# Modulation tiles moved between stages, and the retention's q/k, v and gate projections made of three passes of split operands

### Which function is being tuned?

```python
# first block
h = _rmsnorm(x, g_mix[l])
rq, rk, rv, rg, nq, nk, nv, xq, gate_logits = jnp.split(h @ w_in[l], split_points, axis=-1)
y_ret = _retention_branch(rq, rk, rv, rg, ret_decay_fwd[l], ret_decay_bwd[l], ret_norm_gain[l], w_ret_o[l])
y_na = _neighbourhood_attention(nq, nk, nv, na_rpb[l]) @ w_na_o[l]
y_xa = _memory_cross_attention(xq, _rmsnorm(mem, g_mem[l]), w_mem_kv[l]) @ w_xa_o[l]
g_ret, g_na, g_xa = jnp.split(jax.nn.sigmoid(gate_logits), N_BRANCHES, axis=-1)
x = x + (g_ret * y_ret + g_na * y_na + g_xa * y_xa) @ w_out[l]
# second block, each of two layers; c_ctx likewise
mod = (silu_c @ w_ada[l] + b_ada[l])[:, None, :]
```

### What was edited?

The 96 modulation tiles are spread over four stages, 32 in `ret_out`, 24 in `na_in`, 20 in `na_out` and 20 in `xa_out`. `ret_qk`, `ret_v0`, `ret_v1` and `ret_gate` are made of split operands: the normed tokens are split once (high by ScalarE, low by VectorE) and the 24 halves of weights one by one (high by ScalarE, low by GpSimd, three halves in flight). The first two q tiles take all their high products ahead of their low ones. The values go through k in the outer loop and token tiles in the inner. A ring slot of these 12 chunks is free when its low parts are made. Behind the gate, VectorE adds the two parts of the tokens together again for the stages that follow. The cosine products of k's rotation go from GpSimd to VectorE.

```diff
+RET_OUT, NA_IN, NA_OUT, XA_OUT = range(4)
+def ada_pattern(number):
+    if number in (RET_OUT, NA_IN):
+        return (KT if number == RET_OUT else 6) * [True, False, True, False, False, False]
+    return 4 * [True, False, True, False, True, False, False, False]
+def ada_tiles(number, m=None):
+    steps = [KT * [4], 12 * [2], 4 * [2, 3], 4 * [2, 3]]
...
+        def ret_high_act(act, q):
+            c, a = q // 2, (q % 2) * HALF * P
+            act.wait_ge(loaded[c % RING], 16 * (c // RING + 1))
+            if q >= SPLITS and q - SPLITS not in range(RET_GATE - SPLITS, RET_GATE):
+                act.wait_ge(*ret_used(q - SPLITS))
+            nc.scalar.activation(ret_parts(q)[0], ring[:, c % RING, a:a + HALF * P], ACT.Copy).then_inc(ret_high_split, 1)
+        def ret_low_pool(pool, q):
+            c, a = q // 2, (q % 2) * HALF * P
+            high, low = ret_parts(q)
+            pool.wait_ge(ret_high_split, q + 1)
+            nc.gpsimd.tensor_tensor(low, ring[:, c % RING, a:a + HALF * P], high.bitcast(F32), ALU.subtract)\
+                .then_inc(ret_low_split, 1)
+        def ret_product(pe, bank, q, k, part, start, stop):
+            high, low = (w[:, k * P:(k + 1) * P] for w in ret_parts(q))
+            if part == "high":
+                pe.matmul(ps[:, bank, :], high, h_round[:, k, 0:SEQ], start=start, stop=False)
+                return pe.matmul(ps[:, bank, :], low, h_round[:, k, 0:SEQ], start=False, stop=stop)
+            return pe.matmul(ps[:, bank, :], high, first_low[:, k, :], start=start, stop=stop)
...
+        def ret_values_pe(pe, tag, q0, bank, between=None):
+            for j in range(4):
+                q = q0 + j
+                if between:
+                    between(j)
+                pe.wait_ge(ret_low_split, q + 1)
+                for k in (2 * j, 2 * j + 1):
+                    high, low = (w[:, (k % 2) * SEQ:(k % 2 + 1) * SEQ] for w in ret_parts(q))
+                    for t in range(4):
+                        own_high, own_low = (a[:, k, t * P:(t + 1) * P] for a in (h_round, first_low))
+                        pe.matmul(ps[:, bank + t, :], own_high, high, start=(k == 0), stop=False)
+                        pe.matmul(ps[:, bank + t, :], own_high, low, start=False, stop=False)
+                        mm = pe.matmul(ps[:, bank + t, :], own_low, high, start=False, stop=(k == KT - 1))
...
-                if last >= 0 and 2 * last not in tile_of:
+                if 0 <= last < RET_HALVES // 2:
+                    sp.wait_ge(ret_low_split, 2 * last + 2)
+                elif last >= 0 and 2 * last not in tile_of:
                     sp.wait_ge(*streamed.at("chunk", last))
...
-            run_plain(pe, "pe", "ret_qk", after_norm(pe, "norm_x"))
+            pe.wait_ge(*rooted.at("norm_x", 0))
+            ret_qk_pe(pe)
...
-            run_values(pe, "pe", "ret_v1", lambda t: rope1_pe(pe, t))
+            ret_values_pe(pe, "ret_v1", RET_V + 4, 4, lambda t: rope1_pe(pe, t))
...
-                group(pe, ("ret_gate", m), [(m + 2) % 8], hs, KT, SEQ_ONLY)
+                pe.wait_ge(ret_low_split, RET_GATE + m + 1)
+                for k in range(KT):
+                    ret_product(pe, (m + 2) % 8, RET_GATE + m, k, "high", k == 0, False)
+                    mm = ret_product(pe, (m + 2) % 8, RET_GATE + m, k, "low", False, k == KT - 1)
...
+            for k in range(KT):
+                dve.wait_ge(*act_moved.at("first high", k))
+                nc.vector.tensor_tensor(first_low[:, k, :], first_rest[:, k, :], h_round[:, k, 0:SEQ].bitcast(F32), ALU.subtract)\
+                    .then_inc(*fused.on("first low", k))
...
+                if m == 7:
+                    dve.wait_ge(*streamed.at("ret_gate", 7, 0))
+                    for k in range(KT):
+                        nc.vector.tensor_tensor(h[:, k, 0:SEQ], h_round[:, k, 0:SEQ].bitcast(F32), first_low[:, k, :].bitcast(F32), ALU.add)\
+                            .then_inc(*fused.on("h again", k))
...
-            run_plain(dve, 1, "na_in")
+            for m in range(12):
+                for t in ada_tiles(NA_IN, m):
+                    modulate(dve, t)
+                if m % 2 == 1:
+                    dve.wait_ge(*streamed.at("na_in", m, 0))
+                    d, s = na_store(m, 0, SEQ, ps[:, m % 8, :])
+                    nc.vector.tensor_copy(d, s).then_inc(*dve_moved.on("na_in", m))
```

More of the change, by code:

```diff
@@ L52 @@
 ADA_TILES = LAYERS * 48
-ADA_STEP = ADA_TILES // (3 * KT)
 HALF_CHUNK = 8
@@ L66 @@
 SPLIT_HALVES = OUT2_HALVES + FFN_HALVES
+RET_V, RET_GATE, RET_HALVES = KT, 2 * KT, 3 * KT
 MOE_ROWS = P + 16 * 16 + 4
@@ L135, in repeated @@
         s.n = n0 + step * trips
[L138 to L146, removed]
+RET_OUT, NA_IN, NA_OUT, XA_OUT = range(4)
+ADA_FIRST = [12, 36, 54, 76]
+def ada_pattern(number):
[4 more added lines that the diff above has]
+    steps = [KT * [4], 12 * [2], 4 * [2, 3], 4 * [2, 3]]
+    first = sum(sum(s) for s in steps[:number])
+    if m is None:
+        return range(first, first + sum(steps[number]))
+    first += sum(steps[number][:m])
+    return range(first, first + steps[number][m])
 def ada_halves():
     out = []
-    for number, first in enumerate(BRANCH_FIRST):
-        out += [2 * first + j for j, weights in enumerate(branch_halves(number)) if not weights]
+    for number, first in enumerate(ADA_FIRST):
+        out += [2 * first + j for j, weights in enumerate(ada_pattern(number)) if not weights]
     return out
@@ L307, in program @@
         w_high, w_low = w_parts[:, :, 0, :], w_parts[:, :, 1, :]
+        gate_parts = arena_round[:, 4096:4096 + SPLITS * 2 * HALF * P].rearrange("p (s b n) -> p s b n", s=SPLITS, b=2)
+        first_rest, first_low = pair(0, KT, SEQ)
         ffn_y = area(18432, KT, ALL)
@@ L358, in program @@
         high_split, low_split = sem("high_split"), sem("low_split")
+        ret_high_split, ret_low_split = sem("ret_high_split"), sem("ret_low_split")
         cleared = sem("cleared")
@@ L546, in hs @@
             return h[:, k, c0:c0 + cn]
-        job_of["norm_x"] = norm_jobs(xs, KT, SEQ_ONLY, ones, D, write_scaled(hs, lambda k, c0: pc("g_mix", k)))
+        job_of["norm_x"] = norm_jobs(xs, KT, SEQ_ONLY, ones, D, write_scaled(lambda k, c0, cn: first_rest[:, k, 0:cn],
+                                                                             lambda k, c0: pc("g_mix", k)))
         job_of["norm_mem"] = norm_jobs(xs, KT, [(SEQ, CTX)], ones, D,
@@ L762, in branch_pe @@
                         w = take(pe)
+                        if tag == "ret_out" and m == 0:
+                            pe.wait_ge(*fused.at(*(("h again", k) if b == 0 else ("ret_gated", k))))
                         mm = pe.matmul(ps[:, (2 * m + b) % 8, :], w, r(k, 0, SEQ), start=(k == 0), stop=(k == kk - 1))
@@ L787, in modulate, with branch_dve @@
                     .then_inc(*modulated.on(t, s, also=(t,) if s == 1 else None))
-        def branch_dve(dve, tag, number):
+        def branch_dve(dve, tag, number, biases):
             for m in range(KT):
-                for t in range((number * KT + m) * ADA_STEP, (number * KT + m + 1) * ADA_STEP):
+                for t in ada_tiles(number, m):
                     modulate(dve, t)
@@ L795, in branch_dve @@
                 y = ps[:, (2 * m + 1) % 8, :]
-                if number == 0:
+                if number == RET_OUT:
                     nc.vector.tensor_tensor(mixed_sum[:, m, :], tmp[:, m % 2, :], y, ALU.mult)\
@@ L806, in branch_dve @@
                         .then_inc(*fused.on(tag, m, "sum"))
-            n, a = 2 * KT * ADA_STEP, number * KT * 2 * ADA_STEP
-            dve.wait_ge(*modulated.at(((number + 1) * KT) * ADA_STEP - 1))
+            n, a = 2 * len(biases), 2 * biases[0]
+            dve.wait_ge(*modulated.at(biases[-1]))
             flat = mods[:].rearrange("p a b -> p (a b)")[:, a:a + n]
@@ L1331, in heads_pool @@
             pool.wait_ge(*act_moved.at("k_pe", l, MLA_H - 1))
-            before = cosines, len(rope1) + (l + 1) * (len(rope2) - len(OF_QUERIES))
+            before = cosines, OF_POOL + (l + 1) * (len(rope2) - len(OF_QUERIES))
             for part in range(2):
@@ L1354, in program @@
         rope1 += [(ret_k[:, t, :], 0, P, "rot128", trig128[:, 0, :], trig128[:, 1, :]) for t in range(4)]
+        OF_POOL = 4
         def full(kind, buf):
@@ L1395, in rope1_dve @@
                 nc.vector.tensor_tensor(tmp[:, 4 + j % 4, :], ps[:, 2 + j % 2, :], s, ALU.mult).then_inc(*roped.on("rope1", "sine", j))
+                if j >= OF_POOL:
+                    nc.vector.tensor_tensor(a, a, rope1[j][4], ALU.mult).then_inc(*roped.on("rope1", "cosine", j))
             for j in (2 * t, 2 * t + 1):
@@ L1398, in rope1_dve @@
                 dve.wait_ge(*roped.at("rope1", "sine", j))
-                dve.wait_ge(cosines, j + 1)
+                if j >= OF_POOL:
+                    dve.wait_ge(*roped.at("rope1", "cosine", j))
+                else:
+                    dve.wait_ge(cosines, j + 1)
```

(107 more changed lines are left out.)

### Where does the old version spend its time?

One profiled execution on the slowest core, in us unless ns is written; L12 is line 12 of the kernel. 1 busy time (PEld: TensorE's weight loads), 2 busy tenths in 40 slices (PEclk: granted clock), 3 DMA queues, 4 the chain that ended last, 5 costly groups with the idle time before them and its releaser, 6 DMA issues.

```text
span 3543.0 us, 32772 instructions
## 1 busy us (share of the span) xinstructions
PE 3298.2 (93%) x12026; PEld 2043.0 (58%) x12026; DVE 1357.9 (38%) x1963; ACT 888.1 (25%) x1559; POOL 678.5 (19%) x424
## 2 busy tenths in 40 slices
PE   7999989999799999799899989999989999889997
PEld 3444454543444444456455768888874655558886
DVE  2337258283200000405678561111133467641113
ACT  1110030110111101202456432121222146532222
POOL 0100020000000000100335412232210033434442
PEclk9999999999899999899999999999999999989999
DMA  4115306251689998511011101111111101112221
GB/s 160 60 59 218 115 24 228 105 214 62 243 321 325 323 325 318 184 54 42 18 34 47 48 36 60 59 71 59 59 48 67 48 17 44 42 66 94 92 94 58
DMA packets 68404, 402.10 MB, mean 113 GB/s; under 512 B 8736, under 2 KB 10144, under 8 KB 26320
## 3 DMA queue, kind: packets, MB, share of 16 engines
q1 hardware_dynamic: 58752, 364.16, 29.3%
q0 software_dynamic: 9552, 36.64, 2.7%
HBM read 369.04 MB, written 16.25 MB: 109 GB/s over the span
## 4 chain that ended last, share of the span: by engine, by line
PE 77%; DVE 9%; DMA 6%; issue 4%; ACT 2%; POOL 1%; SPq 0%; DVEq 0%; ACTq 0%; POOLq 0%
PE ps L647 14%; PE ps L1676 9%; PE ps L1678 9%; PE ps L1677 9%; PE ps L2189 7%; PE ps L763 6%; PE ps L1214 6%; DMA ring<-in_stream 5%; PE ps L2204 3%; DVE work L470 3%; PE ps L1200 3%; PE ps L733 2%; PE ps L676 2%; PE ps L1179 2%; PE ps L2099 1%
## 5 line engine op out<-in xcount | busy, mean ns | idle before, releaser
L1677 PE MATMUL ps<-arena_round 128*128 128x512 f32 (+1 forms) x1584 | 541.1, 354 | 0.0
L2040 POOL TENSOR_TENSOR arena_round<-ring,arena_round 128x1024 fp32r<-128x1024 f32 x148 | 355.6, 2404 | 716.2 <-ACT arena_round L1857 715.9
L647 PE MATMUL ps<-h,ring 128*128 128x512 f32 (+1 forms) x1152 | 429.2, 535 | 4.3 <-DVE mods L810 3.2
L1676 PE MATMUL ps<-h_round,arena_round 128*128 128x512 f32 (+1 forms) x1056 | 378.6, 358 | 13.1 <-DVE arena_round L581 12.9
L647 PEld LDWEIGHTS ps<-h,ring 128*128 128x128 f32 x1152 | 219.8, 191 | 213.8 <-issue 205.2
L2189 PE MATMUL ps<-ring,arena 128*128 128x512 f32 x736 | 332.1, 601 | 11.5 <-DMA ring<-in_stream 8.8
L1678 PE MATMUL ps<-h_round,arena_round 128*128 128x512 f32 (+1 forms) x1056 | 335.6, 360 | 0.0
L1677 PEld LDWEIGHTS ps<-arena_round 128*128 128x128 f32 x1584 | 298.5, 188 | 44.4
L1214 PE MATMUL ps<-work,arena 128*128 128x512 f32 (+1 forms) x560 | 272.5, 574 | 14.1 <-ACT work L1267 13.9
L1676 PE MATMUL ps<-arena_round 128*128 128x512 f32 x720 | 258.9, 360 | 8.5 <-DVE h_round L1772 4.5
L1200 PE MATMUL ps<-arena_round 128*128 128x512 f32 (+2 forms) x504 | 246.7, 563 | 6.3 <-ACT arena_round L1242 6.3
(11 more groups left out here) (301 smaller groups left out, 4162.7 us busy)
## 6 DMA issues: line engine op xcount, KB each, us to landing
ring<-in_stream SPq DMA_DIRECT2D x324, 1024.0 KB, 4.9
y_rows<-arena POOLq DMA_DIRECT2D x23, 512.0 KB, 7.2
arena<-arena SPq DMA_DIRECT2D x72, 96.0 KB, 2.2
arena<-arena SPq DMA_DIRECT2D x24, 192.0 KB, 3.0
x<-in_xT SPq DMA_DIRECT2D x4, 512.0 KB, 6.0
h_rows<-arena POOLq DMA_DIRECT2D x4, 512.0 KB, 3.6
arena<-in_trig POOLq DMA_DIRECT2D x2, 1024.0 KB, 5.6
arena<-arena SPq DMA_DIRECT2D x16, 128.0 KB, 2.4
```

The costliest lines, as they stand in the source:

```text
L647: mm = pe.matmul(ps[:, banks[pi], 0:cn], w, rhs(k, c0, cn), start=(k == 0), stop=(k == K - 1))
L1676: pe.matmul(ps[:, banks[pi], 0:cn], wh, high[:, c0:c0 + cn], start=start, stop=False)
L1677: pe.matmul(ps[:, banks[pi], 0:cn], wh, low[:, c0:c0 + cn], start=False, stop=False)
L2040: nc.gpsimd.tensor_tensor(w_low[:, s, :], ring[:, c % RING, a:a + HALF * P], w_high[:, s, :].bitcast(F32), ALU.subtract).then_inc(low_spli ...
```

### How long did it take before?

| | |
|---|---|
| time, median of 3 runs | 3550.29 us (3550.23 to 3557.49) |
| the profiled execution's own time | 3544.87 us |
| its span in the trace | 3543.0 us |
| PE busy | 3298.2 us (93%) |
| PE weight loads (PEld) | 2043.0 us (58%) |
| DVE busy | 1357.9 us (38%) |
| ACT busy | 888.1 us (25%) |
| POOL busy | 678.5 us (19%) |
| chain that ended last | PE 77%, DVE 9%, DMA 6%, issue 4%, ACT 2%, POOL 1% |

### Did it help?

The edit saved 1.2% of the run time.

The changed kernel takes 3510.59 us (median, 3501.65 to 3513.99), the kernel before, measured beside it, 3553.42 us; the ratio is 0.9881, 95% interval 0.9855 to 0.9907. The profiled execution took 3501.65 us, its span is 3499.8 us.

What follows compares the result with a forecast made beforehand. TensorE was taken to bound the touched stages, with VectorE and the transfers delaying two later ones a little. Cheaper products 32 us, less 4 for seams, plus 12 from tiles: 40 us less, 3510 us, range 3499 to 3523.

Steps and rivals of the forecast that it cites:

- the first term: Retention's projections: 192 products of three split passes instead of fp32, 32 us less, minus 4 us for seams.
- Splitting is hidden: Projections: a half of weights costs ScalarE 1.05 and GpSimd 2.40 us against 5.5 us of passes; hidden except at seams.
- The term for the seams: Retention's projections: 4 us taken off the products' 32 us saving, for places where splitting or copies are not hidden.
- the seams that the forecast named: First q tile waiting for the tokens' split, the values' copies coming at once, the decay's short operations delaying a ScalarE split.
- about even: Behind the gate, tokens are put together again, but the first tile is enough to start: no net change expected.
- The term for the tiles: `na_out` and `xa_out`: with 20 modulation tiles instead of 32 TensorE alone sets the pace, 6 us less each, 12 together.
- VectorE and the transfers: In two later stages, `na_out` and `xa_out`, these hold TensorE up a little: 89 us each against 82.5 of products.
- `na_in` did not grow: `na_in`: two modulation tiles per output tile stay under its 6.9 us, so the stage should not get longer.

### Why was the prediction right, and where its terms were off?

The forecast was 40 us less, 3510 us: 32 us of cheaper products, less 4 us for seams (the places where one stage hands over to the next), and 12 us from the moved tiles. Measured were 3510.59 us, and the two traces differ by 43.2 us, of which the products with their seams are 24.8 and the two stages with the tiles 12.7. Both mechanisms are as forecast. That the sum lands within 1 us is luck: the first term gave 3.2 us less than forecast; 5.7 us of the difference between the traces stand in neither term, 3.4 of them the granted clock behind `na_out` and `xa_out`; and the kernel before took 3553.42 us beside the change, against the 3550.29 us that the forecast started from.

- **Main cause: the retention's projections bound by TensorE, and made of cheaper passes.** One fp32 product of 512 columns costs 0.859 us, three passes 0.695. With them the stage behind the gate began 24.8 us earlier. That the passes set the pace was tested by adding a fourth to each of the 192 products: the stage behind the gate began 40.4 us later, against 40.9 by the price of a pass, once two waits that the longer work covers are taken off. With the split operands alone, the tiles left where they were, the launch took 3521.95 us against 3550.16. The Trainium skill agrees on what fp32 is: "FP8 and Floating Point Precision", section "TensorE Precision Notes", counts four passes for true fp32; the trace has 0.859 us, 3.7 times one pass of 0.232.
- **Splitting is hidden, as forecast.** ScalarE and GpSimd need 3.45 us for a half of weights that TensorE works on for 5.6; TensorE waited for a split of weights only once, 1.8 us at the gate, and its first wait, for the norm and the tokens' split, grew from 5.1 to 5.8 us.
- **The term for the seams was too small: 4 us forecast, 7 measured.** By their price the products should save 32 us; the start of the stage behind the gate moved by 24.8. The loss is nearly all in the values, which became 3.8 us shorter and not 10.7. All four token tiles now end together, and TensorE waits 1.7 us behind them. The profile names no releaser; by the order of the code it waits for the tiles' copies, of which ScalarE's stand behind a split. Then the second rotation waits 3.4 us for VectorE, which makes another norm first; and after that wait the clock granted was 0.76 for 6 us. Of these three only the copies were among the seams that the forecast named. With VectorE's sine ahead of that norm and two splits ahead of ScalarE's wait, the stage behind the gate began 3.9 us earlier. The forecast did not look at what stood ahead of the rotation on VectorE, whose slack the faster products had used up.
- **The 7 us are what was lost less what was won.** The wait ahead of `ret_out`, which the forecast held to be about even, fell from 2.9 us, for ScalarE's activation of the condition, to 0.9, for the first tile of tokens: it was 2.8 or 2.9 us in all four traces with fp32 products, and 0.9 in all four with split operands. The norm's products ahead of the gate took 7.3 us in the changed kernel's trace against 8.8 before, and that is chance: two of the four traces with split operands have 8.8 as well.
- **The term for the tiles was right: 12 us forecast, 12.7 measured.** The two stages lost 6.1 and 6.6 us, to 84.5 us each, where 6 and 6 were forecast. With the tiles alone moved they took the same 84.5 us, and the launch 3534.81 us against 3550.16. The stages behind them were 1.7 us shorter each, but the tiles are not shown to be the reason: in the trace of the kernel before, the granted clock fell there, to 0.51 for 3.5 us and to 0.61 for 4.4 us, and with the split operands alone, the tiles in their old places, the same stages were as short as with the tiles moved.
- **The reason given for the tiles, "VectorE and the transfers", was right but not weighed.** With VectorE's work on the tiles halved and all transfers kept, the stages took 88 us against 91 before and 84.5 with the tiles moved: so about 2.5 us of each are VectorE's. That is one run, and `na_out` with its tiles in their old places took 94.9 us in another. The other 3.6 to 4.0 us go with the transfers through three slots; whether by their size or by the order of weights and tiles is open, since halving the size of some of them hardly made them land earlier.
- **`na_in` did not grow**, as forecast: 82.65 us before and after, with 24 tiles in it.

### What carries over to other kernels?

Where TensorE multiplies fp32 without a pause and ScalarE and GpSimd are idle, three passes of split operands save what the two prices say; take the price of a pass from a stage of the kernel that already runs so. The saving is lost first where a stage hands over: for every stage that gets shorter, look at what the other engines do in order around its ends, and whether their slack was larger than the saving. Side work that rides in the weights' ring belongs where TensorE's work per chunk is longest. A difference of 2 us in one stage is put down to a change only when the granted clock was the same in both traces, or when a trace without that part of the change does not show it.

### What did the runs show of the hardware that was not expected?

The granted clock fell behind some waits of TensorE and not behind others like them. The rows show the changed kernel behind the wait of 3.4 us for VectorE, then the kernel before behind `na_out`, then the same place with the split operands alone; the columns end with PEclk, the DMA share and GB/s:

```profile
core 0: us, PE busy (x) PEld busy (x) DVE busy (x) ACT busy (x) POOL busy (x), PEclk, DMA share, GB/s
106.00:112.00 6.00, 6.00 (x18) 3.46 (x18) 4.74 (x7) 0.00 (x0) 4.03 (x3) 0.76 0.01 3
626.50:630.00 3.50, 3.46 (x8) 2.83 (x9) 0.00 (x0) 0.00 (x0) 0.00 (x0) 0.51 0.76 316
609.40:612.90 3.50, 3.50 (x16) 3.09 (x17) 0.00 (x0) 0.00 (x0) 0.00 (x0) 1.00 0.63 265
```

In the first row a part of the 6 us ran at the lower level (1.2 GHz); at full clock (2.4 GHz) the same work would have taken 1.4 us less (0.24 of 6 us). In the second, nearly all of it did, after a wait of 2.1 us for VectorE; in the third, after one of 1.9 us, nothing did, and behind `xa_out` in that same trace a wait of 2.1 us was followed by 1.00 as well. The first passes of q, from 22.57 us on, lie 0.43 us apart in the changed kernel instead of 0.232, at a clock of 0.52 and 0.63.

The same code can go either way between executions. From 20 to 24 us, where the kernel before and the one with the tiles alone moved do the same, the clock was 1.00 in the one and 0.50 in the other. `ret_out` took 110.1 us in the kernel before, and 113.2 us with the tiles alone moved, where 0.50 was granted for its first 4 us, after the same wait of 2.9 us. What decides it, no run here shows. A difference of 2 or 3 us in one profiled stage is therefore read together with its clock.
